# Turns of the raw compressed keys and values, spread between the pieces of the next projection block

**Profile.** How to read it: one execution, slowest core, us unless ns; L and a number is a source line. 1 busy time by engine, 2 the same in 40 slices (tenths; PEclk the granted TensorE clock), 3 DMA queues, 4 the chain that set the end, 5 groups by cost and what they waited for, 6 DMA issues and landing times.

```text
span 1111.4 us, 15624 instructions
## 1 busy us (share of the span) xinstructions
PE 1056.0 (95%) x6125; PEld 726.8 (65%) x6125; DVE 471.0 (42%) x1009; ACT 372.6 (34%) x721; POOL 111.6 (10%) x147
## 2 busy tenths in 40 slices
PE   6999999999999999899999999998989999999994
PEld 6967899999878889668644434337667834343432
DVE  4644656666446544666411111017664701111104
ACT  4354445555345454763111111012463201110100
POOL 0621101111001000340000000000132000000000
PEclk9999999999999999999999999999999999999998
DMA  9943576555346426009999999994346789999993
GB/s 334 218 148 124 181 228 211 168 182 198 136 168 226 139 76 244 4 4 399 384 423 421 421 421 421 419 391 146 111 184 240 328 349 421 421 420 421 421 414 123
DMA packets 93923, 296.98 MB, mean 267 GB/s; under 512 B 9951, under 2 KB 42895, under 8 KB 70287
## 3 DMA queue, kind: packets, MB, share of 16 engines
q1 hardware_dynamic: 92254, 290.08, 68.0%
q0 software_dynamic: 1584, 5.77, 1.4%
HBM read 294.58 MB, written 1.25 MB: 266 GB/s over the span
## 4 chain that ended last, share of the span: by engine, by line
PE 80%; DMA 9%; DVE 5%; ACT 3%; issue 2%; POOL 0%; SPq 0%; POOLq 0%; DVEq 0%; ACTq 0%
PE ps L843 34%; PE ps L1213 17%; PE ps L1243 8%; DMA w<-in_moe_w_up 5%; PE ps L784 4%; PE ps L1194 3%; DMA w<-in_moe_w_down 3%; PE ps L914 2%; PE ps L1254 2%; PE ps L947 2%; PE ps L928 2%; PE ps L791 1%; PE ps L837 1%; DMA w<-in_w_out 1%; PE ps L1069 1%
## 5 line engine op out<-in xcount | busy, mean ns | idle before, releaser
L1442 DVE TENSOR_TENSOR plo<-w,phi 128x1024 fp32r<-128x1024 f32 (+3 forms) x143 | 174.5, 1235 | 161.4 <-ACT phi L2065 160.3
L2065 ACT CAST phi<-w 128x1024 fp32r<-128x1024 f32 (+3 forms) x143 | 144.8, 1030 | 173.0 <-PE ps L843 155.7
L1213 PE MATMUL ps<-w,arena 128*64 128x512 f32 x576 | 149.7, 595 | 3.0 <-DMA w<-in_moe_w_up 3.0
L843 PE MATMUL ps<-hTr,phi 128*128 128x256 f32 x472 | 134.1, 284 | 0.0
L843 PE MATMUL ps<-hTr,plo 128*128 128x256 f32 x472 | 133.6, 283 | 0.0
L843 PE MATMUL ps<-yTr,phi 128*128 128x256 f32 x472 | 133.6, 283 | 0.0
L1911 DVE CAST hots<-ps 128x256 fp32r<-128x256 f32 x16 | 6.8, 425 | 214.2 <-PE ps L1225 214.2
L1213 PEld LDWEIGHTS ps<-w,arena 128*64 128x64 f32 x576 | 46.5, 137 | 76.1 <-issue 75.0
L843 PE MATMUL ps<-phi,yTr 128*128 128x512 f32 (+2 forms) x240 | 92.8, 387 | 3.5 <-issue 1.9
L843 PE MATMUL ps<-phi,hTr 128*128 128x512 f32 (+2 forms) x240 | 93.7, 390 | 0.0
L843 PEld LDWEIGHTS ps<-hTr,phi 128*128 128x128 f32 x472 | 90.6, 192 | 0.1
(11 more groups left out here) (305 smaller groups left out, 1725.6 us busy)
## 6 DMA issues: line engine op xcount, KB each, us to landing
w<-in_moe_w_gate SPq DMA_DIRECT2D x38, 1024.0 KB, 15.8
w<-in_moe_w_up SPq DMA_DIRECT2D x34, 1024.0 KB, 21.8
w<-in_moe_w_down SPq DMA_DIRECT2D x30, 1024.0 KB, 19.4
w<-in_w_up SPq DMA_DIRECT2D x22, 1024.0 KB, 7.4
arena<-in_moe_w_gate SPq DMA_DIRECT2D x18, 1024.0 KB, 18.4
arena<-in_moe_w_up SPq DMA_DIRECT2D x16, 1024.0 KB, 15.5
arena<-in_moe_w_down SPq DMA_DIRECT2D x16, 1024.0 KB, 16.5
w<-in_w_out SPq DMA_DIRECT2D x6, 2048.0 KB, 9.2
```

What stands on the lines that cost most here:

```text
L843: ins_ = e.matmul(o, l[a], r[b], start=first and i == 0, stop=last and i == 2, skip_group_check=group)
L1213: ins_ = e.matmul(bank[64 * ee:64 * ee + 64, :], xg[:, k, o:o + 64], half_view(kind, p, ee, ab)[:, c, :], start=(k == 0), stop=(k == 7))
L1442: e.tensor_tensor(plo[:, 0:m], slots[u % 3][:, j * m:j * m + m], phi[:, 0:m].bitcast(F32), ALU.subtract).then_inc(s_cut)
L2065: e.copy(pieces[p % 4][0][:, 0:m], slots[u % 3][:, j * m:j * m + m]).then_inc(s_cast)
```

**Timings so far.**

| what | value |
|---|---|
| profiled execution, time | 1113.22 us |
| profiled execution, span | 1111.4 us |
| PE (TensorE) busy | 1056.0 us, 95% |
| DVE (VectorE) busy | 471.0 us, 42% |
| ACT (ScalarE) busy | 372.6 us, 34% |
| mean granted TensorE clock | 0.993 |
| chain that ended last | PE 80%, DMA 9%, DVE 5%, ACT 3%, issue 2% |
| HBM traffic | 294.58 MB read, 266 GB/s over the span |

**Reference program.**

```python
proj = x @ nsa_w_in                       # 256 x 2596
q, kc, vc, ks, vs, kw, vw, gate_logits = split(proj)
q, ks, kw = partial_rope(q), partial_rope(ks), partial_rope(kw)

def compress(t, pe, w1, w2):              # windows of 32 tokens, stride 16
    blk = t[:, tok_idx] + pe              # 15 windows, 4 heads
    return silu(blk.reshape(..., 32 * 64) @ w1) @ w2

k_cmp = partial_rope(compress(kc, ...)); v_cmp = compress(vc, ...)
# three softmax branches: on k_cmp/v_cmp, on selected blocks of ks/vs, on a window of kw/vw
# then the output projection, a layer norm, and the experts
```

**Patch.** In TensorE's program the six steps that turn the raw compressed keys and values are made a function of the step. Before, all six ran ahead of block `n4`, followed by the turns of the selection keys (`ks`). Now steps 0 and 1 run, then piece 0 of `n4`, then steps 2, 3 and 4, then piece 1, step 5, the `ks` turns, and piece 2. The number of instructions and what each computes stay as they are, and so do the programs of the other engines. The two banks of block `n4` are claimed ahead of the turns.

```diff
             for i in range(4):
                 e.wait_ge(*B.empty("n", i))
-            for kv in range(2):
-                for c in range(0, 5, 2):
-                    i = 3 * kv + c // 2
-                    bk = claim("kc", i)
-                    m = min(2, 5 - c)
-                    for q in range(2 * m):
-                        c0 = 704 + kv * 256 + (c + q // 2) * 64
-                        w = 64 if c == 4 else 128
-                        ins_ = e.transpose(bk[0:w, q * 128:q * 128 + 128], pj[:, q % 2, c0:c0 + w], ident)
-                    ins_.then_inc(B.sem_full("kc", i))
-            e.wait_ge(s_rope, 2)
-            turn_cols("ks", pj, 1280 - 64, 5, 64)
+
+            def turn_compressed(i):
+                kv, c = i // 3, i % 3 * 2
+                bk = claim("kc", i)
+                m = min(2, 5 - c)
+                for q in range(2 * m):
+                    c0 = 704 + kv * 256 + (c + q // 2) * 64
+                    w = 64 if c == 4 else 128
+                    ins_ = e.transpose(bk[0:w, q * 128:q * 128 + 128], pj[:, q % 2, c0:c0 + w], ident)
+                ins_.then_inc(B.sem_full("kc", i))
...
             bks, p0 = two_banks("n", 6), first_piece("n4")
-            tok3_steps(bks, h1, 420, p0, range(3))
+            for j in range(2):
+                for i in range(3 * j, 3 * j + 2):
+                    turn_compressed(i)
+                tok3_steps(bks, h1, 420, p0, range(j, j + 1))
+                turn_compressed(3 * j + 2)
+            e.wait_ge(s_rope, 2)
+            turn_cols("ks", pj, 1280 - 64, 5, 64)
+            tok3_steps(bks, h1, 420, p0, range(2, 3))
             e.wait_ge(*loaded("cmp"))
             e.wait_ge(s_kcz, 8)
             await_empty("kc")
```

**Forecast.** The prediction took TensorE to bound the stretch: 3.6 us of turns plus 7.2 us of products, 10.8 against 14.32 us, gains 3.5 us. It forecast 1109.3 us, between 1107.3 and 1111.8.

**After the run.** Run time stayed within half a per cent, down by 0.32%.

With the change the kernel takes 1108.52 us (median of 6 runs, 1107.61 to 1109.48) beside 1112.63 us before (6 runs, 1111.13 to 1113.56). The ratio is 0.9968, 95% interval 0.9958 to 0.9977, so 4.1 us or 0.37% less, in the interval 2.6 to 4.7 us. The profiled execution has a span of 1106.8 us where before had 1111.4.

A forecast was written before the change was run, and what follows sets the result against it.

The forecast's parts named there:

- The sum: First raw turn to first hidden layer: 30 turns 3.6 us plus 36 products 7.2 us, 10.8 against 14.32, gain 3.5 us.
- The split: Same stretch: 1.3 us lost to waits for PSUM banks, the rest of the loss to the clock at 0.50.
- two losses lie in there: Stretch 400.54 to 414.86 us: fifth and sixth turn wait 1.3 us for banks; half clock slows selection-key turns and first products.
- The slack: Sixth turn near 407.4 us, copy ending near 408, about 1 us later; its hidden layer starts no sooner than 411.
- The gain reached the end: After the stretch, casts, second hidden layer's weight load, attention and expert loads follow TensorE, so the 3.5 us should last.
- The way to be slower: Shorter bursts hold half clock 4 us longer, over the hidden layers too: 2 us lost, 1114.5 us; slower by over 0.2%: 0.05.

**Why the prediction was right in its sum and wrong in its split.**

**The main cause.** TensorE's turns (transposes) waited for PSUM banks that ScalarE had not yet emptied. Nine steps of turns, six for the raw compressed keys and values and three for the selection keys, share four banks, and ScalarE needs 1.0 to 1.2 us to copy out a full raw step. Before the change the last step of the selection keys could start only 6.13 us after the first raw turn, when the copy of the fifth raw step was done. With products put between the turns the time from the first raw turn to the first hidden layer, the stretch, is 10.16 us instead of 14.32 for the same 30 turns and 36 products. In these traces about 3.1 of the 4.16 us are the banks and 1.0 us is TensorE's clock. The medians moved by as much as the stretch, 1112.63 to 1108.52 us.

Five kernels show the mechanism, all with the clock at 1.00 in the whole stretch. With small idle products in the pauses of the old order, the last step still waited for its bank until 6.11 us and the stretch was 13.28 us. With two more banks in the old order it was 11.66. With only the selection keys moved behind two pieces it was 11.89. With one break instead of two it was 11.09, where 11.2 had been worked out from the ends of the copies, and with the change it is 10.16.

**The sum held, whatever the causes.** The prediction priced the stretch free of disturbance at 10.8 us, 3.6 for 30 turns and 7.2 for 36 products, and so a gain of 3.5 us. Such a sum takes every loss away and doesn't ask what made it, so its coming true says nothing for the causes named beside it. The products took 7.1 us. The turns took 3.0 us, 0.10 us each and not 0.12: the price had been taken from the duration of a row, 1.69 us for 14 turns, which holds the tail of the last turn, and not from start to start (ten turns from 406.62 to 407.63 us are 1.01). This term, 0.6 us too large, is why the gain of the stretch was forecast at 3.5 and came at 4.2; the time of 1108.52 us lies 0.8 under the forecast 1109.3.

**The split failed.** The step "two losses lie in there", 1.3 us of waits at the fifth and sixth raw step and the rest the clock, was wrong. The row of 2.65 us for ten turns of the selection keys was read as slow turns. Undisturbed, ten turns and the tail of the last are a row of 1.25 us; the row before held two waits for banks besides. That the idle products left the last step at 6.11 us, and brought the stretch down by 1.04 us only, shows the clock's part. The clock did drop to 0.50, 1.2 GHz, but from about 405.5 to 408.9 us, when all the waits but the last were over. The table of waits had given 1.3 us because it was asked for the products and turns alone; asked for all engines it also has 0.9 us at the weight loads of the selection keys. The pauses of the weight loads, 1.03, 0.78, 0.31, 0.38 and 0.49 us, add up to 2.99 of the 3.1 us, and the chain of waits names ScalarE from 400.74 to 406.62 us without a break.

**Where luck came in.** By the prediction's account only the fifth and sixth raw step had to find their banks free, and one break would have done. That one break left a wait of 0.54 us ahead of the last step of the selection keys, and a stretch 0.93 us longer. That two breaks free this step too was not worked out; they happened to suffice.

**The slack held.** The prediction said that the sixth raw step could come later, with its copy done near 408 us, since the hidden layer that needs it starts no sooner than 411. The copy ended at 407.19 and the hidden layer began at 410.02, without a wait.

**The gain reached the end.** The output projection's load stands in the chain from 426.08 us before and from 421.24 after, 4.84 us earlier, and a load of the experts from 703.83 and 699.02, 4.81 us earlier. The spans end 1111.4 - 1106.8 = 4.6 us apart. Of each of these 0.68 us lay ahead of the stretch already.

**The way to be slower did not happen.** Shorter bursts of turns and products did not pull the clock down; it was 1.00 in the whole stretch with two breaks and with one. (The price of this way was also added up 0.3 us short: 2 us lost on 1112.76 is 1114.8, not 1114.5.)

**The clock.** In the profiled execution before, TensorE was busy for 0.23 us of the microsecond from 402, then for 0.66, 0.71 and 0.86 us, and the clock stood at 0.76 in the microsecond from 405 and at 0.50 in the next. Thin microseconds did not always bring this: with the selection keys moved, TensorE was busy for 0.80, 0.41 and 0.46 us of three in a row, and the clock stayed at 1.00. The Trainium skill, "TensorE: Matmul & The Clock Gate", Part 1: The HAM clock gate, says that the throttled state is the default and that activity releases it; the trace agrees so far that the clock fell behind the thin microseconds and came back behind full ones. The Trainium skill, "TensorE: Matmul & The Clock Gate", Part 4: PE-mode transpose, also says that the full clock "doesn't engage" for transposes, as a transpose "doesn't count as PE-busy the same way". By that rule a run of 30 turns should endanger the clock even without pauses. In the kernel with more banks the products came back 4.69 us after the first turn, and the clock stayed at 1.00; in the kernel before they came back 6.47 us after it, and the clock had fallen. Whether the pauses or the turns themselves pulled it down before, no run here tells apart.

**What stays open.** How often the clock falls in this place before the change. There is one trace of the kernel before, with a stretch of 14.32 us; 13.28 us, the stretch with small idle products, stands for what it takes when the clock does not fall. The medians of four kernels go with 13.28. The selection keys moved, more banks and one break lie 1.4, 1.6 and 2.2 us below it and gained 1.5, 1.6 and 1.95 us in the medians, where against 14.32 it would be 2.4, 2.7 and 3.2 (the last outside its interval, 0.4 to 2.7 us). The wide idle products, with a stretch of 14.48 us, lie 1.2 us above it and cost 1.8 us, interval 0.2 to 3.2. The small idle products gained nothing in the median. That fits a kernel before whose clock mostly does not fall there, which would leave 3.1 us of gain, all of it the banks'. The change's own 4.1 us, measured twice, is nearer to the full 4.16, and its intervals (2.6 to 4.7 and 2.9 to 5.9 us) hold both. The runs do not settle it.

**What to carry to other kernels.**

Where one engine fills a few PSUM banks in bursts and another empties them more slowly, count steps against banks over everything that shares them, not only over the steps of the burst: here the wait that ended last lay in the next group of turns, which only inherited the banks. Long independent work put between the steps, or banks that lie idle, buys the time back, and the ends of the emptying copies tell in advance how much (a last step at 6.2 us was forecast for one break, and 6.23 measured). Price short instructions from start to start and not by the duration of their row, and look at the chain and at the pauses of the weight loads before calling a long row slow work.

**What the runs showed of the hardware.**

- An idle product with an fp32 operand of 256 columns stood in the trace as two records, and three such products took 402.28 - 400.98 = 1.30 us, 0.43 each, so about 0.22 a record. Idle products meant for a pause of 0.8 us overran it.
- The clock's falls move between executions and kernels. In windows of 6 us the profiled executions show a low clock between 756 and 768 us and in the last ones, from 1092 or 1098 us, in each kernel, at 402 to 414 us only in the kernel before, and the one with small idle products has one at 78 to 84 us (0.72) that no other has. The same casts of ScalarE, which lay 0.45 us ahead of the kernel before until 81.3 us, lie 1.20 us behind it at 86.5. So its stretch began at 401.65 and not near 400, and its profiled span of 1111.0 us, beside 1111.4, shows little of the 1.04 us.
